# Decay sums of a gated delta rule: from matmuls into PSUM to a broadcast transfer from a scratch, masked on GpSimd

**Profiler page.** How to read it: one execution, slowest core, us unless ns; L and a number is a source line. 1 busy time by engine, 2 the same in 40 slices (tenths; PEclk the granted TensorE clock), 3 DMA queues, 4 the chain that set the end, 5 groups by cost and what they waited for, 6 DMA issues and landing times. The chain is left out here.

```text
span 2886.6 us, 37488 instructions
## 1 busy us (share of the span) xinstructions
PE 2706.7 (94%) x15153; PEld 1826.3 (63%) x15153; DVE 943.8 (33%) x2004; ACT 562.4 (19%) x1312; POOL 395.5 (14%) x438
## 2 busy tenths in 40 slices
PE   6999999999899999999999879999998599999993
PEld 3555677677567777777777768888754244444441
DVE  4444344334333453445435331222122411111113
ACT  2122122212122132223222231111000011111110
POOL 3111221221221221122111200000000000000002
PEclk8999999999999999999999599999999699999997
DMA  6112211312100110111011346650211599999995
GB/s 240 37 37 85 81 45 63 82 52 77 49 19 13 31 32 1 31 32 32 1 32 32 123 162 219 201 168 23 88 58 45 194 420 422 424 420 420 408 408 210
DMA packets 162502, 398.08 MB, mean 138 GB/s; under 512 B 11579, under 2 KB 102971, under 8 KB 150019
## 3 DMA queue, kind: packets, MB, share of 16 engines
q1 hardware_dynamic: 147842, 361.14, 33.7%
q0 software_dynamic: 6176, 21.83, 2.0%
q10 hardware_dynamic: 8336, 13.03, 1.2%
HBM read 323.02 MB, written 73.14 MB: 137 GB/s over the span
## 5 line engine op out<-in xcount | busy, mean ns | idle before, releaser
L483 PE MATMUL at_p<-ring,hT 128*128 128x512 f32 x1152 | 539.5, 615 | 1.1 <-PEq L2812 1.1
L1064 PE MATMUL dn_p<-hT,ring 128*128 128x344 f32 x1536 | 476.1, 454 | 0.0
L483 PEld LDWEIGHTS at_p<-ring,hT 128*128 128x128 f32 x1152 | 304.5, 274 | 167.3 <-issue 90.6
L1064 PEld LDWEIGHTS dn_p<-hT,ring 128*128 128x128 f32 x1536 | 277.9, 191 | 116.5
L2008 PE MATMUL mx_prod<-hT,ring 128*128 128x256 f32 (+1 forms) x1024 | 233.3, 381 | 3.0 <-PEq L2812 3.0
L2008 PEld LDWEIGHTS mx_prod<-hT,ring 128*128 128x128 f32 x1024 | 194.4, 190 | 31.1 <-issue 3.1
L2008 PE MATMUL mx_prod<-oBT,ring 128*128 128x256 f32 (+1 forms) x512 | 119.7, 388 | 12.5 <-DMA ring<-in_w_out_b 12.5
L1677 POOL TENSOR_SCALAR ring<-ring,conv_w 128x1024 f32<-128x1024 f32 x24 | 68.4, 2850 | 364.1 <-ACT ring L1309 364.1
L2008 PEld LDWEIGHTS mx_prod<-oBT,ring 128*128 128x128 f32 x512 | 99.4, 194 | 27.8 <-DMA ring<-in_w_out_b 12.9
L2654 PE MATMUL ex_ps_g<-ring,ex_xT 128*128 128x512 f32 x256 | 114.5, 600 | 0.0
L2681 PE MATMUL ex_y_ps<-ring,ex_hidT 128*128 128x512 f32 x256 | 114.1, 599 | 0.0
(11 more groups left out here) (455 smaller groups left out, 3455.0 us busy)
## 6 DMA issues: line engine op xcount, KB each, us to landing
ring<-in_w_e_gate SPq DMA_DIRECT2D x32, 2048.0 KB, 12.6
ring<-in_w_e_up SPq DMA_DIRECT2D x32, 2048.0 KB, 14.9
ring<-in_w_e_down SPq DMA_DIRECT2D x32, 2048.0 KB, 16.5
y_scratch<-tails SPq DMA_DIRECT2D x16, 2048.0 KB, 8.3
ring<-in_w_in SPq DMA_DIRECT2D x13, 2048.0 KB, 14.0
ring<-in_w_in SPq DMA_DIRECT2D x32, 512.0 KB, 6.9
mx_w_a<-in_w_out_a SPq DMA_DIRECT2D x32, 256.0 KB, 2.7
y_scratch<-ex_y ACTq DMA_DIRECT2D x16, 512.0 KB, 11.3
```

The lines of the kernel that those rows point to most:

```text
L483: mm = nc.tensor.matmul(bank, perm_tokens(m.hT, g, t, k), weights[:, k, :], start=(k == 0), stop=(k == KD - 1))
L1064: mm = nc.tensor.matmul(bankp[j][:, 0:C3], weights[:, k, WPOS[part], :], m.hT[:, k, j * C3:(j + 1) * C3], start=(k == 0), stop=(k == KD - 1))
```

**Old kernel.**

- median of 3 runs: 2884.35 us (2884.29 to 2886.47)
- the profiled execution: its time, its span: 2888.38 us, 2886.6 us
- busy over the span: PE, DVE, ACT, POOL: 94%, 33%, 19%, 14%
- 775 to 1590 us (this stage): PE, DVE, ACT, POOL busy: 798.1, 349.5, 213.6, 163.2 of 815 us
- granted TensorE clock, 770-800, 800-860, 1430-1553 us: 0.77, 0.97, 1.00
- DMA share in 800-860 us, before head 0's recurrence: 0.00

**Computes.**

```python
gc = jnp.cumsum(g, axis=2)
gch = jnp.moveaxis(gc, 3, 2)
causal = jnp.tril(jnp.ones((C, C), dtype=bool))
decay = jnp.exp(jnp.where(causal, gch[..., :, None] - gch[..., None, :], -jnp.inf))
lower = jnp.where(strict, jnp.einsum('bnihd,bnjhd->bnhij', kb, k) * decay, 0.0)
a_intra = jnp.einsum('bnihd,bnjhd->bnhij', q, k) * decay
```

**Patch.** The sums are made once for all heads: one more matmul at slot 6 puts the running sums of all 64 (chunk, head) pairs as 64 rows into PSUM, VectorE copies them to `X`, and a transfer stores them to a scratch in device memory. For each head a transfer reads that head's 8 rows of 128 to all 128 partitions, straight into `decay` (512 KB written in pieces of 512 B); GpSimd adds the causal mask in place, before that head's first tap in its order; ScalarE takes the exponential in place. The matmuls of `decay_sums` are gone, and the items of a head go from 104 to 102.

```diff
-        ITEMS = 96 + 2 + 2 + 2 + 2
+        ITEMS = 96 + 2 + 2 + 2
@@ sync
+                def spread_sums(h):
+                    if h:
+                        sp.wait_ge(S["aT_ready"], 2 * h)
+                    sp.dma_start(decay, m.gc_scr[:, h:h + 1, :].rearrange("c o k -> o c k").to_broadcast([P, NC, P])
+                                 ).then_inc(S["sums_landed"], 16)
+
+                sp.wait_ge(S["sums_kept"], 1)
+                sp.dma_start(m.gc_scr.rearrange("c h k -> (c h) k"), X[0:64, :]).then_inc(S["sums_stored"], 16)
+                sp.wait_ge(S["sums_stored"], 16)
+                spread_sums(0)
                 for h in range(DNH):
...
                         sp.dma_start(m.p_S[h - 1], S_[:, (h - 1) % 2, :]).then_inc(S_stored[(h - 1) % 2], 16)
+                    if h + 1 < DNH:
+                        spread_sums(h + 1)
@@ tensor
                     nc.tensor.matmul(x[1][:, 0, 0:64], m.triu, g, start=True, stop=True)
+                    nc.tensor.matmul(x[1][0:64, 1, :], g, m.triu, start=True, stop=True)
                     nc.tensor.matmul(x[2][:, 0, 0:64], m.ones, g, start=True, stop=True).then_inc(S["gc_done"], 1)
...
-                def decay_sums(h):
-
-                    for u in range(2):
-                        nc.tensor.matmul(x[u], m.ident_b, bcast(m.mask_decay.unsqueeze(1), [P, 4, P]),
-                                         start=True, stop=False, skip_group_check=True)
-                        for c in range(4):
-                            mm = nc.tensor.matmul(x[u][:, c, :], bcast(m.g_all[:, 4 * u + c, h:h + 1], [P, P]), m.triu,
-                                                  start=False, stop=True, skip_group_check=True)
-                        mm.then_inc(S["R_done"], 1)
-                        yield
...
-                    yield from decay_sums(h)
@@ scalar
-                    act.wait_ge(S["R_done"], 2 * h + u + 1)
-                    if h:
-                        act.wait_ge(S["aT_ready"], 2 * h)
+                    act.wait_ge(S["sums_masked"], h + 1)
                     for c in range(4 * u, 4 * u + 4):
-                        nc.scalar.activation(decay[:, c, :], x[u][:, c % 4, :], ACT.Exp,
+                        nc.scalar.activation(decay[:, c, :], decay[:, c, :], ACT.Exp,
@@ vector
+                nc.vector.tensor_copy(X[0:64], x[1][0:64, 1, :]).then_inc(S["sums_kept"], 1)
@@ gpsimd
+                def mask_sums(h):
+
+                    pool.wait_ge(S["sums_landed"], 16 * (h + 1))
+                    nc.gpsimd.tensor_tensor(decay, decay, bcast(m.mask_decay.unsqueeze(1), [P, NC, P]), ALU.add
+                                            ).then_inc(S["sums_masked"], 1)
...
                         g = h + 1
+                        mask_sums(g)
                         tap0(g, "k")
                         tap0(g, "q")
```

More of the change, by code:

```diff
@@ L965, in stage_deltanet @@
                        "evac_act ssq_done ssq_kept weight_ready root_ready tap0 conv_done silu_done squared "
-                       "R_done decay_ready KK_done U_ready QK_done kv_turned kv_ready "
+                       "decay_ready KK_done U_ready QK_done kv_turned kv_ready "
                        "aT_ready turned_T Tt_ready T_ready Us_ready M_done M_copied TMt_done blocks_ready "
@@ L970, in stage_deltanet @@
                        "tails_kept pool_step raw_zero tapped S_zero ba_zero ba_kept ba_turned rows_landed conv_turned "
-                       "conv_ready")
+                       "conv_ready sums_kept sums_stored sums_landed sums_masked")
         S_stored = [semaphore(nc, m, f"dn_S_stored{i}") for i in range(2)]
@@ L2857, in build @@
                                         ("w_e_gate", "w_e_up", "w_e_down"))
+    m.gc_scr = nc.dram_tensor("gc_scratch", [NT, DNH, P], F32, kind="Internal").ap()
     m.h2_scr = nc.dram_tensor("h_scratch", [TOK, D], F32, kind="Internal").ap()
```

**After the run.** Change in run time: +0.85%.

The changed kernel takes 2908.8 us (median of 4 runs, 2903.9 to 2913.9) against 2884.3 us: 1.0085 times the time before, 95% interval 1.0069 to 1.0100. It is slower by some 24 us, and no longer as even from run to run.

A forecast was written before the change was run, and what follows sets the result against it. TensorE was taken to set the pace around the change. The terms 17.8 + 1.4 - 0.4 (one added matmul) - 9.5 - 2 gave 7.3 us saved at best, taken as 6.4: 2878.0 us, range 2871.5 to 2885.0.

The forecast's parts named there:

- The matmuls taken out are worth 2.22 us a head, 17.8 us in all, since TensorE sets the pace.: Recurrent stage: removing each head's mask and sum matmuls frees 2.22 us of TensorE, 17.8 us over eight heads, almost fully saved.
- head 0's matmuls: Head 0 ran the removed matmuls at a lower clock, so removing them gives some 1.4 us more.
- other engines' waits: Recurrent stage: TensorE is busy 798 of 815 us, and nearly all other engines' waits are for it.
- From head 1 on, transfer and mask are hidden.: Heads after 0: transfer starts amid the previous head's levels, mask precedes slot 0, first tap needs it only after slot 6.
- Head 0 has no lead; the chain of store, transfer, mask and tap costs 9.5 us, and the clock 2 more.: Head 0: VectorE's taps begin near 822, not 812.58; the 9.5 us delay reaches TensorE whole, the clock's fall costs 2.
- The transfer, taken at 4 us: Head 0's chain: the 512 KB transfer, 7.0 us when four run together, is taken as 4 us alone.
- The recurrence is filled slightly thinner, about 1 us.: Recurrence: slightly thinner filling lowers the saving from 7.3 us at best to 6.4.
- The other side: transfer and mask come late and hold the tap.: Strongest way to a slower kernel: key tap held about 2.85 us, seven times; chance of slower 0.11.
- The forecast of 2898 us for this case: Kernel time if late transfer and mask hold the key tap seven times: about 2898 us.

**Why the prediction was wrong.**

The forecast was a gain of 6 us; the kernel became 24 us slower. **The main cause is the slow transfer in the levels**, the many small matmuls that build a head's triangular inverse just before its recurrence. A head's sums are read for 128 partitions from rows 4 KB apart; that takes 8.0 us, and beside it blocks of instructions come late (in the levels looked at, one began to move at 884.8 us and the next at 895.8, where in the kernel before one came every 3.9 to 4.7 us). TensorE stops inside the small matmuls, and after the longest of these stops it comes back at half clock. With rows 1 KB apart, and nothing altered but the scratch's layout, the transfer takes 3.6 us and the kernel 2885.1 us, 23.7 less than the 2908.8 of the change. By the trace, 4.3 us of that are head 0's shorter wait (8.0 instead of 12.3 us); the rest, about 19 us, is put down to the levels by subtraction. The trace of the changed kernel, of its quickest run, shows some 9 us of them: 5.5 us more waits, and 6.8 us worked at half clock. A slow transfer of the same kind, added to the kernel before where nothing reads it, cost 19.4 us, and there the trace shows the whole: 8.9 us more waits and 24.2 us more at half clock. A quick one of the same size cost nothing (0.9996 times the time before). That it is the transfer, and its slow form, is shown by these runs; whether its length or something else that goes with rows 4 KB apart does it is not. That TensorE waits for instructions meanwhile is read from the queues and from where it stops, and was not tried by itself.

Point by point:

- *The matmuls taken out are worth 2.22 us a head, 17.8 us in all, since TensorE sets the pace.* Right. With the transfers put behind the levels, head 0's mask behind its first tap and the square sums of the queries three items later, a later head takes 95.5 us against 97.65, and the kernel 2867.1 us, 0.9933 of the time before (0.9916 to 0.9949). Two readings under it were off without harm: head 0's matmuls took 3.8 us, 1.6 more than a later head's and not 1.4; and other engines' waits are not nearly all for TensorE, since GpSimd's longest in total, 364 us, is for ScalarE.
- *From head 1 on, transfer and mask are hidden.* This is the step that failed. The reasoning asked only whether the sums come in time for the tap that follows, and they do: in the levels looked at, the mask was done at 898.4 us and the next tap began at 922.6. It put the transfer's cost to TensorE itself at nothing, and did not ask what else uses the DMA engines meanwhile. That cost was about 20 us: with the transfers moved behind the levels, at the same 8.0 us each, the kernel took 2887.2 us, 21.6 less. The Trainium skill (Runtime: NRT & Kernel Launch, section Instruction fetch mechanics) says that instructions come in 16 KiB blocks through a DMA queue of their own, at a cost that is mostly hidden; the trace agrees on the blocks (two packets, 0.03 MB) and differs on the cost, with a wait of 4.4 us at the end of one transfer.
- *Head 0 has no lead; the chain of store, transfer, mask and tap costs 9.5 us, and the clock 2 more.* The mechanism was right, and the sizes were somewhat small. The transfer, taken at 4 us, took 8.2, so TensorE waited 12.3 us instead of 0.98, 11.3 more. By the record of the granted clock it then worked 9.5 us at the half level, against 3.4 before, which cost 3 us. That is some 14 us where the forecast had 11.5. With the mask put behind the first tap for head 0 alone the wait was 0.59 us and the kernel took 2896.7 us, 12 less. The Trainium skill (TensorE: Matmul & The Clock Gate, section HAM oscillation — how this bites in real kernels) says that waits for data between stretches of matmuls send the array back to half clock, which is then paid at each restart; the windows agree, with 0.57 granted in the 10 us after this wait.
- *The recurrence is filled slightly thinner, about 1 us.* Mis-sized: it cost 6.4 us. With two items fewer per head the square sums of the queries come up before VectorE is done with their bank. The wait is 0.3 us in each of seven heads, and in four of them it was followed by 3.4 us at half clock. With these sums three items later there was neither, and the kernel took 2902.4 us, 6.4 less.
- *The other side: transfer and mask come late and hold the tap.* The loss came, but not that way: in all seven later heads GpSimd, done with the mask, waited over 17 us for ScalarE before the key tap. The forecast of 2898 us for this case was the nearest to what was measured, by luck.

Head 0's mask behind its tap, the transfers behind the levels and the later query sums gave 12.1, 21.6 and 6.4 us alone, 40.1 in sum, and 41.7 together. The changed kernel was timed apart from these; as shares of the time before, taken beside each, the sum is 0.0160 and the whole 0.0152. So nothing of size is left over.

**What to carry to other kernels.**

A transfer that lands long before anyone needs it may still cost: here blocks of instructions came late beside a slow one, and a stretch of many small matmuls uses instructions up fastest (some 100 matmuls in 4 us of the levels, some 20 in 4 us of the recurrence). The weights' transfers in the same levels, four at a time and with the engines over nine tenths busy, did no such harm, so look at the form of a transfer and not only at its bytes. Put slow transfers beside long matmuls, and look at the waits put down to issue. And where an engine that is always busy loses filler, look at every wait that the filler had covered: here a wait of 0.3 us on TensorE was followed in four heads of seven by 3.4 us at half clock, which cost 1.7 us each.

**What the runs showed of the hardware.**

- The same bytes in the same pieces of 512 B, read by all partitions, took 8.3 us from rows 4 KB apart and 3.7 us from rows 1 KB apart (448 KB; 8.0 and 3.6 for 512 KB from the scratch).
- Beside one slow transfer the instruction queues moved no block for 8 us (886.5 to 894.5 us of the changed kernel), and TensorE went on 1.8 us after the transfer had landed. In the kernel before, in the same levels, a block began every 3.9 to 4.7 us. In both slow cases looked at TensorE went on 2.3 us after the next block had begun to move (895.8 and 898.1 us in the changed kernel; 879.8 and 882.2 in the kernel before with the slow transfer added).
- After a wait of 0.29 us before one-column matmuls the granted clock fell, in four heads of seven, to its lower level for 3.4 us (0.61 in the 4 us window shown). In other kernels with the same wait it fell in four heads (rows 1 KB apart), three (transfers behind the levels) and one (head 0's mask behind its tap). With the same matmuls three items later and no wait it stayed at 1.00; what stands just before them changed as well.
- GpSimd added a 128x128 bf16 mask, repeated, to 128x1024 f32 in 2.00 us, less than the 2.85 us of its tap with a scalar over as many elements.
